# A two-block transformer kernel: ScalarE instead of GpSimd rounds a few weight panels, and a sum of squares is folded in three additions

## The chip, the cores and the metric

The kernel runs on one core of a Trainium2 chip. The metric is the device time of one execution in microseconds. Three executions of the kernel before took 1812.67, 1813.88 and 1814.19 us; their median, 1813.88 us, is the time before.

## The reference, cut to what matters

The program computes two different transformer blocks one after the other, in fp32, for 256 tokens of width 1024 (and, in the first block, 256 context tokens). The change lies in the second block, which has two layers, and at the end of the first block that leads into it. Cut to what is computed there:

```
h = rms_norm(h) * final_norm_w            # end of the first block
for l in range(2):
    u    = rms_norm(h) * attn_norm[l]
    proj = u @ w_in[l]                    # 1024 x 7424; values come first
    ...                                   # three kinds of attention, gated
    h    = h + merged @ w_out[l]
    m    = relu(rms_norm(h) * mlp_norm[l] @ w_mlp_in[l]) ** 2    # 1024 x 4096
    h    = h + m @ w_mlp_out[l]
```

## The kernel before, in words

**Panels.** All weights come from HBM as a stream of panels of 128 x 2048 numbers, 1 MB each. SyncE loads panel after panel into the four slots of `landing`. An fp32 product is made of three products of rounded numbers: a panel is split into a high part `whi` (the panel rounded by writing it in the format fp32r) and a low part `wlo` (panel minus high), and so are the activations (`xhi`, `xlo`). TensorE multiplies high by high, high by low, and low by high. `whi` and `wlo` have two slots each, so the high of panel g waits until TensorE has read the high of panel g-2 (`hi_used`) and VectorE has made the low of g-2 (`lo_done`). Panels are numbered within a layer: 0 to 29 are the input projection, then the branches, the output projection, 16 MLP panels from `O_MIN`, and 16 of the second MLP weight.

**Who makes what.** The low is always made by VectorE, in two halves (`low_half`, L791). The high is made by GpSimd (`high`, L704 to L707: a small first instruction and two halves), or by ScalarE (`weights_high`, L1823: two halves) for the panels in the tuple `ACT_HIGH`, in which before stand 7 to 28 of a layer, the last two of the output projection, and `O_MIN`. `layer_high(l, i)` is ScalarE's call for panel i of layer l. TensorE starts a panel when both halves of its high are there (`highs_in`), and starts its last pass when the low is there (`lows_in`).

**Order.** Each engine runs one list of instructions in the order in which the program is written; engines wait for each other by semaphores. Nothing is planned at run time.

**Boundaries.** Between two stages stands a boundary: the new h is summed, split and squared. `boundary(j)` is written for ScalarE (highs of h, L1734, and squares of four blocks, L1738 and L1741) and for VectorE (h, the lows of h, L878, and the low of the next stage's panel 0). The four blocks of squares are added up by VectorE (`fold`, L895 to L898), then by TensorE with a matrix of ones (`boundary_sums`, L2440, which gives `summed`), and ScalarE takes the inverse root (`boundary_rms`, L1716 and L1717; in layer 0 `first_rms` and one more step of VectorE, after which `inv_done` follows). j is 0 at the entry of layer 0's projection, 2 at that of layer 1's, and 1 and 3 at the MLPs. At j = 0 there are two sets of squares.

**TensorE around the change.** Layer 0 runs projection panels 0, 1, 2, then `boundary_sums(0)`, then panel 3, within which `turn_rstd` (L2937) turns the inverse roots for the values. Layer 1 runs panels 0 and 1, then `boundary_sums(2)`, panel 2, `turn_rstd`, and panel 3. An MLP runs panels 0 and 1, `boundary_sums`, then panel 2; panel 3 waits until VectorE has added the two halves of panel 1's result (`both_halves`, L1653), which frees its PSUM banks. Behind that addition stands `rectified` (L1659).

**ScalarE around the change.** At the head of a layer ScalarE does the boundary's highs and squares, then waits for `summed` and takes the root, then waits for `proj_turned` (`turn_rstd`) and copies the turned roots (`token_rstd`, L2061), and then takes the values out of PSUM as panels finish (`projected`, L2081, L2078). It does so in each layer in this order:

```
boundary(...)                                     # highs of h, squares
boundary_rms(2 * l, step)                         # layer 0: first_rms()
act.wait_ge(proj_turned, at(proj_turned, l, 1))
a.activation(token_rstd[:], ...).then_inc(token_set, 1)
for i in range(N_HEADS):                          # projected(i), layer_high(l, i + 2), ...
```

Of the kernel before, what the change touches and what calls it, by code (L numbers as in the profile page):

```python
# [20 lines left out]
ALU = mybir.AluOpType  # L21
# [196 lines left out]
def build(nc, stream, xT, ctxT, vec1, vec2, lbrow, hyw, mats, tabs, masks, posemb, hyc, window, zT, spectra, out):  # L218
    with ExitStack() as ctx:
# [181 lines left out]
        N_FIRST = 8  # L401
        ACT_HIGH = (*range(7, 29), O_OUT + 2, O_OUT + 3, O_MIN)
        WIN_HIGH = tuple(range(N_FIRST + 8, N_FIRST + 15))
# [163 lines left out]
        def at(s, l, c, base=0):  # L567
            return l * per[s.name] + (base + c)
# [119 lines left out]
        def _(pool):  # L688
# [53 lines left out]
            def highs(begin, end):  # L742
                whole = -(-begin // UNROLL)
                for g in range(begin, whole * UNROLL):
                    high(g, g % SLOTS, g // SLOTS)
                with pool.Fori(whole, end // UNROLL) as i:
                    for j in range(UNROLL):
                        high(i * UNROLL + j, j, i)
                for g in range(end - end % UNROLL, end):
                    high(g, g % SLOTS, g // SLOTS)  # L750
# [13 lines left out]
        def _(dve):  # L764
# [126 lines left out]
            def fold(j, n=1):  # L891

                dve.wait_ge(sq_done, 22 + 4 * j + 4)
                for sq in squares_of[:n]:
                    v.tensor_tensor(sq[:, 0], sq[:, 0], sq[:, 1], ALU.add)  # L895
                    step(v.tensor_tensor(sq[:, 2], sq[:, 2], sq[:, 3], ALU.add))
                    step(v.tensor_tensor(sq[:, 0], sq[:, 0], sq[:, 2], ALU.add))
                    last = v.tensor_tensor(sq[:, 0, 0:T], sq[:, 0, 0:T], sq[:, 0, T:], ALU.add)  # L898
                last.then_inc(folded, 1)
# [485 lines left out]
            for l in range(LAYERS):  # L1385
# [280 lines left out]
                def low_min(i):  # L1666
                    low(first[0] + i, (first[1] + i) % SLOTS)
                low_min(1)
                fold(2 * l + 1)
                both_halves(0, 0)  # L1670
                low_min(2)
# [25 lines left out]
        def _(act):  # L1697
# [28 lines left out]

            def boundary(j):
# [22 lines left out]
                high(3)  # L1750
                for b in range(1 if j == 0 else 2, 4):
                    square(b)
# [298 lines left out]
            act.wait_ge(final_set, 1)  # L2051
            boundary(0)

            for l in range(LAYERS):
                link[0], link[1] = l, 0
                if l == 0:
                    first_rms()
                else:
                    boundary_rms(2 * l, step)
                act.wait_ge(proj_turned, at(proj_turned, l, 1))  # L2060
                a.activation(token_rstd[:], ps[:, 1, 0:2 * TT], ACT.Identity).then_inc(token_set, 1)  # L2061
# [58 lines left out]

                for i in range(N_HEADS):
                    if i < N_VALUES:
                        projected(i)
                    if i == 14:
                        head_swap(4)
                    if i + 2 in ACT_HIGH:
                        layer_high(l, i + 2)
# [102 lines left out]

                log_exp()
                boundary(2 * l + 1)
                mfirst = layer_panel(l, O_MIN)

# [24 lines left out]
                if l < LAYERS - 1:  # L2259
                    boundary(2 * l + 2)  # L2260
                assert link[1] == per["act_link"], link[1]
# [3 lines left out]
        def _(pe):  # L2265
# [45 lines left out]

            def wide_panel(g, s, b0):
                highs_in(g)
                for k in range(KD):
# [618 lines left out]
            for l in range(LAYERS):  # L2933
# [10 lines left out]
                def proj(i):  # L2944
# [9 lines left out]
                    elif i < N_VALUES:  # L2954
                        last = panel(g, s, token(opened(halves_of(j)), 0, COLS),
                                     within=turn_rstd if l == 0 and i == 3 else None,
# [170 lines left out]
                def up(i, g, s):  # L3127
# [6 lines left out]
                    elif isinstance(i, int) and i == N_MIN - 1:  # L3134
                        last = last_panel(g, s, halves_apart(b0, 0), T, outs_lo=halves_apart(b0, 1))
                    else:
                        last = wide_panel(g, s, b0)
                    last.then_inc(panel_used, 1)
# [108 lines left out]
```

## Time and profile before

| | |
|---|---|
| median of three executions | 1813.88 us |
| profiled execution, its own time | 1814.63 us |
| span of the profiled execution (first to last instruction) | 1812.8 us |
| TensorE (PE) matmuls busy | 1786.9 us, 99% |
| VectorE (DVE) busy | 1255.6 us, 69% |
| ScalarE (ACT) busy | 521.8 us, 29% |
| GpSimd (POOL) busy | 509.2 us, 28% |
| mean granted TensorE clock | 0.999 |

Times in the profile count from the first instruction. TensorE's matmuls overlap: one starts every 0.12 us (256 columns) while the profile gives each about 0.28 us, so TensorE's busy time hides short gaps, and a gap is better read from the starts of the instructions. The entry of layer 0's projection lies at 907 to 945 us, its MLP's at 1178 to 1206, the entry of layer 1's projection at 1358 to 1390, and its MLP's at 1624 to 1650.

### The profile page before, as it was taken

The numbers are of one execution on the slowest core, as the hardware profiler recorded it, in microseconds if no ns is written. First come the engines' busy times: TensorE is split into PE (matmuls) and PEld (weight loads), VectorE is DVE, ScalarE is ACT, GpSimd is POOL, SyncE is SP. The second block draws the span as 40 slices with busy tenths as digits, with TensorE's granted clock in tenths as the row PEclk, the third lists the DMA queues.
The fourth block names the chain that finished last, engine by engine and source line by source line (L and its number), as shares of the span: only waits on it lengthen the run. The fifth ranks groups of instructions, "written<-read, shape, count | busy, mean of one in ns | idle before, by whom it ended". The sixth has DMA issues, their size and how long they took to land.

```text
span 1812.8 us, 30044 instructions
## 1 busy us (share of the span) xinstructions
PE 1786.9 (99%) x11832; PEld 1601.6 (88%) x11832; DVE 1255.6 (69%) x1660; ACT 521.8 (29%) x882; POOL 509.2 (28%) x568
## 2 busy tenths in 40 slices
PE   7999999999999999999999999999999999999999
PEld 4777777888999979888999999988899999998888
DVE  6657564336348787788697976886658896787665
ACT  3000001003123422322145545432113554542210
POOL 2221211221234014444340002364433000336442
PEclk9999999999999999999999999999999999999999
DMA  9347774321333424455544433445555443445552
GB/s 376 140 160 301 268 260 153 121 93 50 116 142 137 156 95 162 165 189 204 189 166 178 163 140 123 180 166 192 200 185 186 163 150 130 148 156 194 193 193 93
DMA packets 45197, 307.06 MB, mean 169 GB/s; under 512 B 5536, under 2 KB 6048, under 8 KB 8736
## 3 DMA queue, kind: packets, MB, share of 16 engines
q1 hardware_dynamic: 41200, 293.71, 44.6%
q10 hardware_dynamic: 3888, 11.78, 1.8%
q8 instruction: 82, 1.34, 0.3%
q14 instruction: 27, 0.22, 0.0%
HBM read 302.33 MB, written 3.15 MB: 169 GB/s over the span
## 4 chain that ended last, share of the span: by engine, by line
PE 91%; DVE 6%; ACT 1%; issue 1%; DMA 0%; ACTq 0%; POOL 0%; DVEq 0%; POOLq 0%
PE ps L2289 45%; PE ps L2337 12%; PE ps L2316 8%; PE ps L2377 7%; PE ps L2383 4%; DVE wlo L791 2%; PE ps L2359 1%; PE ps L2363 1%; PE ps L2360 1%; PE ps L3002 1%; PE ps L2553 1%; PE ps L3026 1%; DVE xparts L878 1%; PE ps L2822 1%; PE ps L3012 1%
## 5 line engine op out<-in xcount | busy, mean ns | idle before, releaser
L791 DVE TENSOR_TENSOR wlo<-landing,whi 128x1024 fp32r<-128x1024 f32 (+1 forms) x482 | 604.8, 1290 | 231.3 <-PE ps L2337 75.3
L2289 PE MATMUL ps<-xparts,whi 128*128 128x256 f32 (+1 forms) x3232 | 494.9, 310 | 2.1 <-ACT xparts L1771 2.1
L2289 PEld LDWEIGHTS ps<-xparts,whi 128*128 128x128 f32 x3232 | 442.1, 191 | 41.7 <-issue 7.5
L704 POOL TENSOR_TENSOR whi<-landing,ones 128x16 fp32r<-128x16 f32 x182 | 85.3, 469 | 1265.7 <-PE ps L2289 705.0
L2289 PE MATMUL ps<-xparts,wlo 128*128 128x256 f32 (+1 forms) x2368 | 347.6, 299 | 0.8 <-DVE wlo L791 0.6
L2289 PEld LDWEIGHTS ps<-xparts,wlo 128*128 128x128 f32 x2368 | 320.4, 191 | 18.9 <-DVE wlo L791 1.6
L706 POOL TENSOR_SCALAR whi<-landing 128x1008 fp32r<-128x1008 f32 x182 | 210.8, 1158 | 0.0
L707 POOL TENSOR_SCALAR whi<-landing 128x1024 fp32r<-128x1024 f32 x182 | 206.8, 1136 | 0.0
L2316 PE MATMUL ps<-xparts,whi 128*128 128x512 f32 x752 | 180.0, 391 | 1.8 <-DVE ws L1653 1.8
L2316 PEld LDWEIGHTS ps<-xparts,whi 128*128 128x128 f32 x752 | 138.3, 188 | 29.1 <-DVE ws L1653 2.2
L2337 PE MATMUL ps<-xparts,whi 128*128 128x256 f32 (+1 forms) x960 | 155.0, 319 | 0.0
L2337 PEld LDWEIGHTS ps<-xparts,whi 128*128 128x128 f32 x960 | 138.2, 190 | 13.7 <-issue 0.8
L2377 PE MATMUL ps<-xparts,whi 128*128 128x512 f32 x592 | 141.4, 391 | 0.1
L1810 ACT ACTIVATE xparts<-big 128x512 fp32r (+3 forms) x66 | 45.9, 697 | 329.2 <-PE ps L2383 176.0
L1823 ACT ACTIVATE whi<-landing 128x1024 fp32r<-128x1024 f32 x114 | 114.2, 1051 | 55.3 <-PE ps L2289 26.8
L2377 PEld LDWEIGHTS ps<-xparts,whi 128*128 128x128 f32 x592 | 108.8, 188 | 21.4 <-DVE xparts L807 0.3
L1920 ACT ACTIVATE big<-ps 128x512 f32<-128x512 f32 x22 | 13.1, 597 | 239.6 <-PE ps L2289 239.5
L1096 DVE TENSOR_TENSOR big<-big,ps 128x512 f32<-128x512 f32 x22 | 15.1, 687 | 95.3 <-ACT big L1920 95.3
L2337 PE MATMUL ps<-xparts,wlo 128*128 128x256 f32 (+1 forms) x480 | 79.5, 318 | 0.0
L2383 PEld LDWEIGHTS ps<-xparts,wlo 128*128 128x128 f32 x592 | 75.9, 191 | 2.9
L2383 PE MATMUL ps<-xparts,wlo 128*128 128x256 f32 x592 | 76.8, 283 | 0.0
L2337 PEld LDWEIGHTS ps<-xparts,wlo 128*128 128x128 f32 x480 | 69.9, 191 | 6.2
(320 smaller groups left out, 1980.9 us busy)
## 6 DMA issues: line engine op xcount, KB each, us to landing
landing<-in_stream SPq DMA_DIRECT2D x248, 1024.0 KB, 4.8
ws<-in_stream SPq DMA_DIRECT2D x25, 1024.0 KB, 4.9
big<-in_stream SPq DMA_DIRECT2D x4, 1024.0 KB, 5.9
spectra<-big ACTq DMA_DIRECT2D x8, 256.0 KB, 4.3
ws<-spectra ACTq DMA_DIRECT2D x2, 1024.0 KB, 4.7
ws<-in_tabs ACTq DMA_DIRECT2D x1, 1280.0 KB, 6.8
h<-in_xT ACTq DMA_DIRECT2D x1, 1024.0 KB, 5.4
ws<-in_ctxT SPq DMA_DIRECT2D x1, 1024.0 KB, 7.4
```

The source lines that it names most:

```text
L704: pool.tensor_tensor(hi[:, 0:FIRST], panel[:, 0:FIRST], ones[:, 0:FIRST], ALU.mult)
L706: pool.tensor_scalar(hi[:, FIRST:half], panel[:, FIRST:half], 1.0, 0.0, ALU.mult, ALU.add).then_inc(hi_done, 1)
L707: pool.tensor_scalar(hi[:, half:n], panel[:, half:n], 1.0, 0.0, ALU.mult, ALU.add).then_inc(hi_done, 1)
L791: ins = v.tensor_tensor(part(wlo[:, s % 2]), part(panel), part(whi[:, s % 2]).bitcast(F32), ALU.subtract)
L878: v.scalar_tensor_tensor(xlo[:, k, 0:T], h[:, k], gain(k), xhi[:, k, 0:T].bitcast(F32), ALU.mult, ALU.subtract).then_inc(norm_lo, 1)
L1810: a.activation(ahi[:, j, :, 0:t], src(i + skip), ACT.Identity).then_inc(act_hi, 1)
L1823: a.activation(hi[:, c], panel[:, c], ACT.Identity).then_inc(act_whi, 1)
L2289: ins = mm(out, a, b, start=first and opens and k == ks[0], stop=last and k == ks[-1], skip_group_check=True)
L2316: last = mm(ps[:, b0 + c].rearrange("p (n t) -> p n t", t=T), whi[:, s % 2, k * COLS + c * P:k * COLS + (c + 1) * P], xparts[:, :, k, 0:T] ...
L2337: ins = mm(out, w[:, s % 2, c], x[:, r % 2, k, 0:t], start=opens_all and opens and k == 0, stop=ends and k == ROWK - 1, skip_group_check=True)
L2377: ins = mm(ps[:, j].rearrange("p (n t) -> p n t", t=T), whi[:, s % 2, k * D + j * P:k * D + (j + 1) * P], xparts[:, :, r % 2 * ROWK + k, 0 ...
L2383: ins = mm(ps[:, j, 0:T], wlo[:, s % 2, k * D + j * P:k * D + (j + 1) * P], ahi[:, r % 2, k, 0:T], start=False, stop=False, skip_group_che ...
```

## The change

ScalarE makes the highs of four more panels of each layer: 1, 2 and 3 of the projection and the second MLP panel (`O_MIN + 1`). GpSimd leaves them out; VectorE and TensorE wait for ScalarE's semaphore there. The calls stand in ScalarE's list at these places: panel 1 of a projection in the boundary before it, behind the last highs of h and ahead of the remaining squares; panels 2 and 3 in layer 0 ahead of `first_rms`, in layer 1 behind `boundary_rms` and behind the copy of `token_rstd`; the MLP panel behind its boundary. `fold` makes three additions per set instead of four, the first of them over twice the length. In the MLP `both_halves(0, 0)` comes ahead of `fold` instead of behind it. `highs` of GpSimd also learns to run a short range without a loop.

```
-        ACT_HIGH = (*range(7, 29), O_OUT + 2, O_OUT + 3, O_MIN)
+        ACT_HIGH = (1, 2, 3, *range(7, 29), O_OUT + 2, O_OUT + 3, O_MIN, O_MIN + 1)
...
 # VectorE, fold
-                    v.tensor_tensor(sq[:, 0], sq[:, 0], sq[:, 1], ALU.add)
-                    step(v.tensor_tensor(sq[:, 2], sq[:, 2], sq[:, 3], ALU.add))
-                    step(v.tensor_tensor(sq[:, 0], sq[:, 0], sq[:, 2], ALU.add))
+                    step(v.tensor_tensor(sq[:, 0:2], sq[:, 0:2], sq[:, 2:4], ALU.add))
+                    step(v.tensor_tensor(sq[:, 0], sq[:, 0], sq[:, 1], ALU.add))
                     last = v.tensor_tensor(sq[:, 0, 0:T], sq[:, 0, 0:T], sq[:, 0, T:], ALU.add)
...
 # VectorE, MLP
                 low_min(1)
+                both_halves(0, 0)
                 fold(2 * l + 1)
-                both_halves(0, 0)
...
 # ScalarE, boundary(j, behind_highs)
                 high(3)
+                behind_highs()
                 for b in range(1 if j == 0 else 2, 4):
                     square(b)
...
-            boundary(0)
+            boundary(0, lambda: layer_high(0, 1))
             for l in range(LAYERS):
                 if l == 0:
+                    layer_high(0, 2)
+                    layer_high(0, 3)
                     first_rms()
                 else:
                     boundary_rms(2 * l, step)
+                    layer_high(l, 2)
                 act.wait_ge(proj_turned, at(proj_turned, l, 1))
...
                 for i in range(N_HEADS):
+                    if i == 0 and l:
+                        layer_high(l, 3)
                     if i < N_VALUES:
                         projected(i)
...
                 boundary(2 * l + 1)
+                layer_high(l, O_MIN + 1)
...
                 if l < LAYERS - 1:
-                    boundary(2 * l + 2)
+                    boundary(2 * l + 2, lambda: layer_high(l + 1, 1))
```

## Rows read from the trace of the kernel before

**Rows 1.** The page, busy time, share of the span and instructions of each engine.

```profile
PE 1786.9 (99%) x11832; PEld 1601.6 (88%) x11832; DVE 1255.6 (69%) x1660; ACT 521.8 (29%) x882; POOL 509.2 (28%) x568
```

**Rows 2.** Waits of PE: who waited for whom, us in total, times, longest.

```profile
PE ps L2440 <- DVE big L898: 1.9, 2, 1.8
...
PE ps L2316 <- DVE ws L1653: 1.8, 2, 0.9
```

**Rows 3.** Windows: stretch, length, busy (count) PE PEld DVE ACT POOL, PEclk, DMA, GB/s.

```profile
722.76:725.10 2.34, 0.27 (x3) 0.01 (x1) 1.29 (x4) 1.46 (x4) 1.28 (x1) 1.00 0.00 0
...
931.74:935.15 3.41, 3.41 (x14) 3.05 (x13) 2.43 (x3) 1.46 (x4) 0.00 (x0) 0.50 0.17 24
```

**Rows 4.** Timeline of PE, layer 0's entry: start, length, instruction, count, idle before and releaser.

```profile
913.36 0.64 PE L2289 MATMUL ps<-wlo,xparts 128*128 128x256 f32 x4
914.30 1.34 PE L2289 MATMUL ps<-whi,xparts 128*128 128x256 f32 x8 [0.30 <-DVE xparts L878]
...
927.80 1.96 PE L2289 MATMUL ps<-wlo,xparts 128*128 128x256 f32 x15
931.53 1.90 PE L2440 MATMUL ps<-big,ones 128*128 128x256 f32 x4 [1.76 <-DVE big L898]
```

**Rows 5.** Timelines of DVE, ACT and POOL in the same stretch.

```profile
923.50 1.51 DVE L895 TENSOR_TENSOR big<-big 128x512 f32<-128x512 f32 x1
...
927.56 0.69 DVE L895 TENSOR_TENSOR big<-big 128x512 f32<-128x512 f32 x1
...
914.75 0.62 ACT L1738 ACTIVATE big<-h 128x512 f32<-128x512 f32 x1
...
916.08 0.62 ACT L1738 ACTIVATE big<-h 128x512 f32<-128x512 f32 x1
...
922.46 2.00 POOL L706 TENSOR_SCALAR whi<-landing 128x1008 fp32r<-128x1008 f32 x1
...
927.93 0.39 POOL L704 TENSOR_TENSOR whi<-landing,ones 128x16 fp32r<-128x16 f32 x1 [2.02 <-PE ps L2289]
```

**Rows 6.** ACT's line L1823 from 900 to 1420 us: ns min/median/max.

```profile
L1823 ACT ACTIVATE whi<-landing x56: 1039/1050/1063, 947.7 to 1414.8; 128x1024 fp32r<-128x1024 f32 x56
```

**Rows 7.** Waits at layer 0's MLP entry, 1180 to 1206 us.

```profile
ACT ws L2237 <- PE ps L2289: 3.2, 1, 3.2
...
PEld ps L2289 <- DVE wlo L791: 0.3, 1, 0.3
```

**Rows 8.** Timelines of PE and DVE at layer 0's MLP entry.

```profile
1197.41 2.07 PE L2289 MATMUL ps<-xparts,wlo 128*128 128x256 f32 x16
1200.37 3.92 PE L2316 MATMUL ps<-xparts,whi 128*128 128x512 f32 x16 [0.89 <-DVE ws L1653]
...
1178.16 1.22 DVE L791 TENSOR_TENSOR wlo<-landing,whi 128x1024 fp32r<-128x1024 f32 x1
...
1196.49 3.22 DVE L791 TENSOR_TENSOR wlo<-landing,whi 128x1024 fp32r<-128x1024 f32 x2
```

**Rows 9.** Timeline of PE at the entry of layer 1's projection.

```profile
1372.47 2.08 PE L2289 MATMUL ps<-wlo,xparts 128*128 128x256 f32 x16
1374.71 0.70 PE L2440 MATMUL ps<-big,ones 128*128 128x256 f32 x2 [0.16 <-DVE big L898]
1375.06 4.18 PE L2289 MATMUL ps<-whi,xparts 128*128 128x256 f32 x32
...
1381.09 0.60 PE L2937 MATMUL ps<-ones,rstd 1*128 1x2 f32 x4
1381.62 4.10 PE L2289 MATMUL ps<-whi,xparts 128*128 128x256 f32 x32
```

**Rows 10.** Timeline of ACT at the entry of layer 1's projection.

```profile
1375.45 0.47 ACT L1716 ACTIVATE rstd<-ps,eps 128x256 f32<-128x256 f32 x1 [9.82 <-PE ps L2440]
1375.95 0.42 ACT L1717 ACTIVATE rstd<-rstd 128x256 f32<-128x256 f32 x1
...
1381.93 0.84 ACT L2081 ACTIVATE ws<-ps,token_rstd 128x256 f32<-128x256 f32 x2
```

More of the change, by code:

```diff
@@ L401, in build @@
         N_FIRST = 8
-        ACT_HIGH = (*range(7, 29), O_OUT + 2, O_OUT + 3, O_MIN)
+        ACT_HIGH = (1, 2, 3, *range(7, 29), O_OUT + 2, O_OUT + 3, O_MIN, O_MIN + 1)
         WIN_HIGH = tuple(range(N_FIRST + 8, N_FIRST + 15))
@@ L743, in highs @@
                 whole = -(-begin // UNROLL)
+                if whole >= end // UNROLL:
+                    for g in range(begin, end):
+                        high(g, g % SLOTS, g // SLOTS)
+                    return
                 for g in range(begin, whole * UNROLL):
@@ L894, in fold @@
                 for sq in squares_of[:n]:
-                    v.tensor_tensor(sq[:, 0], sq[:, 0], sq[:, 1], ALU.add)
-                    step(v.tensor_tensor(sq[:, 2], sq[:, 2], sq[:, 3], ALU.add))
-                    step(v.tensor_tensor(sq[:, 0], sq[:, 0], sq[:, 2], ALU.add))
+                    step(v.tensor_tensor(sq[:, 0:2], sq[:, 0:2], sq[:, 2:4], ALU.add))
+                    step(v.tensor_tensor(sq[:, 0], sq[:, 0], sq[:, 1], ALU.add))
                     last = v.tensor_tensor(sq[:, 0, 0:T], sq[:, 0, 0:T], sq[:, 0, T:], ALU.add)
@@ L1666, in low_min @@
                 def low_min(i):
-                    low(first[0] + i, (first[1] + i) % SLOTS)
+                    low(first[0] + i, (first[1] + i) % SLOTS, layer_made(l, O_MIN + i))
                 low_min(1)
+                both_halves(0, 0)
                 fold(2 * l + 1)
-                both_halves(0, 0)
                 low_min(2)
@@ L1725, in norm_rms, with boundary @@
                 rms(rstd[:, n % 2], ps[:, bank, 0:T], D, 0, step).then_inc(rstd_done, 1)
-            def boundary(j):
+            def boundary(j, behind_highs=lambda: None):
                 gain = boundary_gain(j)
@@ L1750, in boundary @@
                 high(3)
+                behind_highs()
                 for b in range(1 if j == 0 else 2, 4):
@@ L2051, in _ @@
             act.wait_ge(final_set, 1)
-            boundary(0)
+            boundary(0, lambda: layer_high(0, 1))
             for l in range(LAYERS):
@@ L2056, in _ @@
                 if l == 0:
+                    layer_high(0, 2)
+                    layer_high(0, 3)
                     first_rms()
@@ L2059, in _ @@
                     boundary_rms(2 * l, step)
+                    layer_high(l, 2)
                 act.wait_ge(proj_turned, at(proj_turned, l, 1))
@@ L2121, in _ @@
                 for i in range(N_HEADS):
+                    if i == 0 and l:
+                        layer_high(l, 3)
                     if i < N_VALUES:
@@ L2125, in _ @@
                         head_swap(4)
-                    if i + 2 in ACT_HIGH:
+                    if i > 1 and i + 2 in ACT_HIGH:
                         layer_high(l, i + 2)
@@ L2232, in _ @@
                 boundary(2 * l + 1)
+                layer_high(l, O_MIN + 1)
                 mfirst = layer_panel(l, O_MIN)
@@ L2259, in _ @@
                 if l < LAYERS - 1:
-                    boundary(2 * l + 2)
+                    boundary(2 * l + 2, lambda: layer_high(l + 1, 1))
                 assert link[1] == per["act_link"], link[1]
@@ L2310, in halves_apart, with wide_panel @@
                 return [(ps[:, b0 + c, half * T:(half + 1) * T], half == 0) for c in range(2)]
-            def wide_panel(g, s, b0):
-                highs_in(g)
+            def wide_panel(g, s, b0, made=None):
+                highs_in(g, made)
                 for k in range(KD):
@@ L2954, in proj @@
                     elif i < N_VALUES:
-                        last = panel(g, s, token(opened(halves_of(j)), 0, COLS),
+                        last = panel(g, s, token(opened(halves_of(j)), 0, COLS), made=layer_made(l, i),
                                      within=turn_rstd if l == 0 and i == 3 else None,
@@ L3136, in up @@
                     else:
-                        last = wide_panel(g, s, b0)
+                        last = wide_panel(g, s, b0, layer_made(l, O_MIN + i) if isinstance(i, int) else None)
                     last.then_inc(panel_used, 1)
```

## The prediction

> **What bounds the kernel now.** I began with the page's row of busy times: TensorE's matmuls cover 99% of the span [rows 1]. The other engines are filled to 69% at most, so making one of them faster gives nothing by itself; a change can win only where TensorE stands still, and lose only where it is made to. So the second view was the waits of TensorE: behind the first block almost nothing is left but 1.9 us for `fold` and 1.8 us for `both_halves` (two times 0.9) [rows 2]. The third view, the timelines at the boundaries, gives the true gaps, from starts, since a listed end overlaps the next start by about 0.16 us. At layer 0's entry 15 matmuls of 0.12 us from 927.80 leave TensorE free at 929.60, and the sums start at 931.53: a gap of 1.93 us. Before it, 4 matmuls from 913.36 end at 913.84 and the next starts at 914.30: 0.46 us for the lows of h [rows 4]. The fourth view, windows with the granted clock, shows a cost that no list of waits has: after the gap of 1.93 us the clock stands at 0.50, that is 1.2 GHz, from 931.74 to 935.15 us; half of that stretch, 1.7 us, is lost. After a gap of 2.34 us at 722.76 it stayed at 1.00 [rows 3]. So a gap of this size may or may not cost the clock.
>
> **Part 1, layer 0's entry: a gain.** The fold is slow there because GpSimd works beside it: its first addition takes 1.51 us while GpSimd's L706 takes 2.00; the same addition alone takes 0.69 [rows 5]. After the change GpSimd has no work until panel 4. ScalarE's list is then: panel 1's high from 914.75 (where its second square starts now), three blocks of squares at 1.33 us each (914.75 to 916.08), panel 2's high [rows 5]. A half of a high takes 1.05 us, two about 2.0 [rows 6], so panel 2's high is done at 914.75 + 2.0 + 4.0 + 2.0 = 922.75; TensorE wants it 48 matmuls before 929.60, at 923.84, less the 0.46 that it gains, and so just gets it. VectorE's low of panel 2 (1.22 for a half that runs alone [rows 8]) ends at 924.1, where the fold began at 923.50 before [rows 5]. One set of the fold is an addition of twice the length (between 0.69 and 1.38; I take 1.2), one of 0.7, and one of half that length, 0.4: 2.3 us, twice 4.6, to 928.7. GpSimd begins panel 4 at 927.93 less TensorE's gain of 0.46, 927.5 [rows 5], so the last 1.2 us go at half speed: 929.9. TensorE is ready at 929.60 - 0.46 = 929.14. A gap of 0.8 is left of 0.46 + 1.93 = 2.39, and a gap that short I expect to keep the clock: gain 1.6 + 1.7 = 3.3 us. Bounds: 0.5 (only the lows' gap goes) to 4.1 (all of it).
>
> By the Trainium skill, "SBUF — State Buffer", section "Who interferes with whom", VectorE with two SBUF inputs and GpSimd exclude each other: the later one waits for the whole instruction of the other. Here both are stretched to about double instead of one standing still, so the trace agrees that they exclude each other, not that one loses all. By the page the fold would end some 0.8 us later than I take it, an estimate, and the gap left would be 1.6.
>
> **Part 2, the MLP's entry, twice: a gain.** TensorE's two gaps are 0.3 us for the low of panel 0 (0.3 in layer 0 [rows 7]; the trace has the same once more in layer 1's MLP, at 0.2) and 1.05 us for `both_halves` of panel 1: 16 matmuls from 1197.41 end at 1199.33, the next starts at 1200.37 [rows 8]. The first goes: VectorE's lows of h are no longer shared with GpSimd's panel 1. The second is a chain on VectorE: fold, two lows, `rectified`, and of these the last two lows took 3.22 us, 1.61 each beside GpSimd's 2.00 [rows 8]; one that runs alone takes 1.22 [rows 8]. I take it that GpSimd's round beside them falls earlier, beside the fold, whose end has room: that is an estimate, from the order of the lists; moving `both_halves(0)` ahead of the fold changes only their order, and the fold then ends nearer to TensorE's sums. I take 1.1 per layer of 1.35 and 1.25, 2.2 in all; bounds 0.5 (the first gap alone) to 2.6. ScalarE's two added instructions of 1.05 us [rows 6] stand in a wait of 3.2 us that it has there for TensorE's first MLP panel [rows 7], and cost nothing; without that wait they would cost their 2.1 us of ScalarE's time ahead of `both_halves(0)`.
>
> **Part 3, layer 1's entry: a gain of 0.6, and two new waits.** The gap before the sums, 1374.71 - (1372.47 + 16 x 0.12) = 0.32 us [rows 9], goes, and so does another 0.3 of the kind of [rows 7]: 0.6 us. But the places of the calls differ from layer 0's. Panel 2's high stands behind `boundary_rms`, which waits for `summed`, and TensorE runs panel 2 straight after it has made those sums: 32 matmuls from 1375.06 [rows 9]; GpSimd had the panel ready. Now TensorE must wait until ScalarE has taken logarithm (1375.45) and exponential (1375.95, 0.42) [rows 10] and rounded both halves: the next instruction starts at 1376.3, just before the exponential's listed end, and 2.0 on [rows 6] it is 1378.3. TensorE's 32 matmuls begin at 1375.06 but take 4.18 instead of 32 x 0.12 + 0.16 = 4.00 [rows 9], so the sums end at about 1375.24. New gap: 3.1 us. Queued behind ScalarE's waiting root are panel 2's high, and behind that VectorE's low of panel 2 and GpSimd's panel 4; none is late after TensorE's own delay. The load queue waits for VectorE's lows, so loads shift by what TensorE shifts. Bounds of this gap: 2.0 (the two halves alone) to 3.5.
>
> Panel 3's high stands behind the copy of the turned roots, which waits for `turn_rstd`, and that comes on TensorE right after panel 2 and right before panel 3. Today ScalarE starts its next instruction at 1381.93 [rows 10]; there the high goes in, ending at 1383.95, and TensorE, which starts panel 3 at 1381.62 now [rows 9], starts at 1384.0: 2.4 us, bounds 2.0 to 2.6. ScalarE's values come later by 2.0 as well, but TensorE asks for them a panel later still. Nothing gives the 5.5 us back: TensorE has no gap behind this but the MLP's.
>
> Either gap can cost the clock too, 1.7 us each as at 931.74 [rows 3]. Sizes do not decide it (1.93 lost it, 2.34 did not). The first is longer than both: I take the loss there and none at the second; bounds 0 to 3.4.
>
> The Trainium skill, "TensorE: Matmul & The Clock Gate", section "What's actually happening", says that the gate's time runs free of the kernel, so that the same gap may cost the clock in one execution and not in the next. The two gaps of [rows 3] agree; by it the kernel before too would have executions 1.7 us shorter than others.
>
> **The sum.** -3.3 - 2.2 - 0.6 + 3.1 + 2.4 + 1.7 = +1.1 us. The profiled execution took 1814.63 us (span 1812.8, and 1.8 around it), so 1815.7 on its scale; it is 0.75 above the median, 1813.88, on whose scale the forecast is 1815.0: no change that can be measured, since 0.2% (3.6 us) is about what a measurement of this kernel can tell from none.
>
> **The rivals.** A: both new gaps cost the clock. For: both are longer than the one that did; against: 2.34 us did not. Price +1.7: 1816.7. [...] B: neither does, and the gains come whole at layer 0. Price -1.7 and -0.8: 1812.5. C: TensorE does not wait in layer 1, because ScalarE is not held (the change would then do what layer 0's does). Against: the lists of ScalarE and TensorE as written, and the 9.82 us that ScalarE stands before its root today [rows 10]. Price: the 7.2 us go, 1807.8, faster by 0.33%. D, on the other side: ScalarE is late with panel 2 at layer 0's entry. It has 8 us of work from 914.75 where GpSimd did the panel beside the squares; if its high comes 1.1 us later than I count, TensorE waits for the high, the fold ends 1 us later, and the gap comes back near the old size with the clock: 2.8 of the 3.3 us are not gained. For: the slack is only 0.6 us (923.8 - 0.46 - 922.75); against: every duration in that sum is steady [rows 6]. Price +2.8: 1817.8, slower by 0.22%.
>
> **How the numbers follow.** Chances: forecast 0.41, A 0.26, B 0.10, C 0.09, D 0.14. Faster by over 0.2% is C and a rest of surprises, 0.10. Slower is D and a little of A with a gain missing, 0.17. The rest, 0.73, is no change. The range reaches from below B to above D, 1810.5 to 1818.5; C is left out, and both clock losses together with both gains at their lower bounds.
>
> **What would show it.** In the profile after: the timeline of ScalarE at layer 1's entry must show L1716, L1717, then two L1823, and TensorE's panel 2 starting only behind them, about 3 us behind its sums; then L2061, two L1823, and panel 3 about 2.4 us behind `turn_rstd`. The waits of TensorE must name ScalarE's L1823. At layer 0's entry the gap before L2440 must be under 1 us and the clock 1.00; at the MLP the gap before panel 3 must be under 0.4. Wrong would be: no wait of TensorE for L1823 (C), a gap of 1.5 us or more before layer 0's sums (D), or a time outside the range.

## The result and the profile after

The kernel after has a median of 1818.77 us over 15 executions (1816.2 to 1820.48 without one disturbed execution, which is left out of all that follows; mean of the 14, 1818.3); the kernel before, run beside it, 1814.05 (1812.67 to 1815.34). The ratio is 1.0021, 95% interval 1.0014 to 1.0028: slower by about 0.2%, at the edge of what was called no change. The forecast was 1815.0. On its own scale the ratio gives 1813.88 x 1.0021 = 1817.7, inside the range; the median itself lies 0.3 above the range's upper end.

The profiled execution took 1818.77, its span 1816.8. First the page's busy times, to be read beside [rows 1], then TensorE's waits, beside [rows 2].

```profile
PE 1787.9 (98%) x11832; PEld 1603.8 (88%) x11832; DVE 1244.4 (68%) x1655; ACT 537.5 (30%) x898; POOL 475.2 (26%) x544
```

```profile
PE ps L2299 <- ACT whi L1827: 5.2, 2, 2.9
...
PE ps L2326 <- DVE ws L1656: 0.8, 2, 0.4
...
PE ps L2299 <- ACT xparts L1737: 0.4, 1, 0.4
...
PE ps L2947 <- DVE rstd L1430: 0.3, 1, 0.3
```

The matmuls of a panel, L2289 before, are L2299 now, the MLP's L2316 is L2326, the sums' L2440 is L2450, `weights_high`'s L1823 is L1827. The 1.9 us for `fold` are gone, the two `both_halves` have gone from 1.8 to 0.8, and a line is new that names ScalarE's highs: two waits, 5.2 us, as much as all that was won elsewhere (the account below). They stand at layer 1's entry, in TensorE's timeline (beside [rows 9]) and ScalarE's (beside [rows 10]):

```profile
1371.42 0.59 PE L2450 MATMUL ps<-big,ones 128*128 128x256 f32 x2
1374.92 5.41 PE L2299 MATMUL ps<-whi,xparts 128*128 128x256 f32 x32 [2.90 <-ACT whi L1827]
1380.17 2.08 PE L2299 MATMUL ps<-wlo,xparts 128*128 128x256 f32 x16
1382.17 0.60 PE L2947 MATMUL ps<-ones,rstd 1*128 1x2 f32 x4
1385.07 5.20 PE L2299 MATMUL ps<-whi,xparts 128*128 128x256 f32 x30 [2.30 <-ACT whi L1827]
```

```profile
1372.05 0.47 ACT L1719 ACTIVATE rstd<-ps,eps 128x256 f32<-128x256 f32 x1 [7.12 <-PE ps L2450]
1372.56 0.42 ACT L1720 ACTIVATE rstd<-rstd 128x256 f32<-128x256 f32 x1
1372.88 1.99 ACT L1827 ACTIVATE whi<-landing 128x1024 fp32r<-128x1024 f32 x2
1382.82 0.17 ACT L2068 ACTIVATE token_rstd<-ps 128x4 f32<-128x4 f32 x1 [7.95 <-PE ps L2947]
1383.02 2.00 ACT L1827 ACTIVATE whi<-landing 128x1024 fp32r<-128x1024 f32 x2
```

ScalarE stands 7.12 us before its root with panel 2's high queued behind it, then does root and high one after the other while TensorE stands. The same happens with panel 3's high behind the copy of the turned roots. TensorE's 32 matmuls then take 5.41 us where they took 4.18 [rows 9], though they are the same: the clock. The windows with the granted clock (beside [rows 3]; the clock stands ahead of the two DMA columns) show three stretches at 0.50, of the length of the one at 931.74 before, and 1.00 at layer 0's sums:

```profile
725.99:729.40 3.41, 3.41 (x19) 3.41 (x18) 3.41 (x10) 2.28 (x5) 0.00 (x0) 0.50 0.00 0
...
1374.52:1377.93 3.41, 3.01 (x14) 3.01 (x15) 1.79 (x2) 0.35 (x1) 0.00 (x0) 0.50 0.18 26
...
1384.76:1388.18 3.42, 3.11 (x14) 3.11 (x15) 3.05 (x6) 1.08 (x4) 0.00 (x0) 0.50 0.15 19
931.00:934.40 3.40, 3.40 (x29) 3.35 (x28) 3.08 (x3) 1.49 (x4) 1.68 (x1) 1.00 0.02 5
```

**Where the 4.0 us came from.** Both programs issue the same 11832 matmuls in the same order, so one matmul can be followed through both traces, and the change of its distance from the span's start is the account:

| stretch, matmul at its end (start before, start after) | predicted | measured |
|---|---|---|
| up to 725.09 (725.02 after) | 0 | -0.07 |
| clock after the first block's end, to 745.09 (746.18) | 0 | +1.17 |
| layer 0's entry, to 949.97 (948.26) | -3.3 | -2.82 |
| MLP 0, to 1358.05 (1355.46) | -1.1 | -0.87 |
| layer 1's entry up to the sums, 1374.71 (1371.42) | -0.6 | -0.70 |
| gap before panel 2, 1375.06 (1374.92) | +3.1 | +3.15 |
| clock behind it, to 1381.09 (1382.17) | +1.7 | +1.22 |
| gap before panel 3, 1381.62 (1385.07) | +2.4 | +2.38 |
| clock behind it, to 1388.05 (1392.85) | 0 | +1.34 |
| MLP 1, to the end | -1.1 | -0.80 |
| sum | +1.1 | +4.00 |

### The profile page after: what moved, and what is told of

Read it like the earlier page. It is cut to its first block, busy times and chain, and to the rows that moved or that the text cites. A ratio compares the mean times of both kernels' runs of the same rounds, so it can differ in the third digit from the quotient of the medians.

```text
span 1816.8 us, 30003 instructions
## 1 busy us (share of the span) xinstructions
PE 1787.9 (98%) x11832; PEld 1603.8 (88%) x11832; DVE 1244.4 (68%) x1655; ACT 537.5 (30%) x898; POOL 475.2 (26%) x544
## 3 DMA queue, kind: packets, MB, share of 16 engines
q8 instruction: 82, 1.34, 0.3%
HBM read 302.33 MB, written 3.15 MB: 168 GB/s over the span
## 4 chain that ended last, share of the span: by engine, by line
PE 93%; DVE 4%; ACT 2%; DMA 1%; issue 1%; ACTq 0%; DVEq 0%
PE ps L2299 46%; PE ps L2347 12%; PE ps L2326 8%; PE ps L2387 7%; PE ps L2393 4%; DVE wlo L795 1%; PE ps L2369 1%; PE ps L2373 1%; PE ps L2370 1%; PE ps L3012 1%; PE ps L2563 1%; PE ps L3036 1%; PE ps L2832 1%; PE ps L3022 1%; PE ps L3111 1%
## 5 line engine op out<-in xcount | busy, mean ns | idle before, releaser
L2299 PE MATMUL ps<-xparts,whi 128*128 128x256 f32 (+1 forms) x3232 | 496.1, 310 | 2.1 <-ACT xparts L1775 2.1
L2299 PEld LDWEIGHTS ps<-xparts,whi 128*128 128x128 f32 x3232 | 443.6, 191 | 41.5 <-issue 7.5
L704 POOL TENSOR_TENSOR whi<-landing,ones 128x16 fp32r<-128x16 f32 x174 | 70.1, 403 | 1303.6 <-PE ps L2299 791.2
L2299 PE MATMUL ps<-xparts,wlo 128*128 128x256 f32 (+1 forms) x2368 | 347.5, 299 | 1.0 <-DVE wlo L795 1.0
L2299 PEld LDWEIGHTS ps<-xparts,wlo 128*128 128x128 f32 x2368 | 320.4, 191 | 18.9 <-DVE wlo L795 1.7
L706 POOL TENSOR_SCALAR whi<-landing 128x1008 fp32r<-128x1008 f32 x174 | 199.5, 1147 | 0.0
L707 POOL TENSOR_SCALAR whi<-landing 128x1024 fp32r<-128x1024 f32 x174 | 199.5, 1146 | 0.0
L2326 PE MATMUL ps<-xparts,whi 128*128 128x512 f32 x752 | 180.0, 391 | 0.8 <-DVE ws L1656 0.8
L2326 PEld LDWEIGHTS ps<-xparts,whi 128*128 128x128 f32 x752 | 138.3, 188 | 28.1 <-DVE ws L1656 1.2
L1827 ACT ACTIVATE whi<-landing 128x1024 fp32r<-128x1024 f32 x130 | 130.1, 1051 | 55.5 <-PE ps L2299 27.4
```

Of the source, the lines that this page charges most:

```text
L704: pool.tensor_tensor(hi[:, 0:FIRST], panel[:, 0:FIRST], ones[:, 0:FIRST], ALU.mult)
L706: pool.tensor_scalar(hi[:, FIRST:half], panel[:, FIRST:half], 1.0, 0.0, ALU.mult, ALU.add).then_inc(hi_done, 1)
L707: pool.tensor_scalar(hi[:, half:n], panel[:, half:n], 1.0, 0.0, ALU.mult, ALU.add).then_inc(hi_done, 1)
L1827: a.activation(hi[:, c], panel[:, c], ACT.Identity).then_inc(act_whi, 1)
L2299: ins = mm(out, a, b, start=first and opens and k == ks[0], stop=last and k == ks[-1], skip_group_check=True)
L2326: last = mm(ps[:, b0 + c].rearrange("p (n t) -> p n t", t=T), whi[:, s % 2, k * COLS + c * P:k * COLS + (c + 1) * P], xparts[:, :, k, 0:T] ...
```

## The experiments

One reading serves all of them. Each execution gives its span and its mean granted clock, and a stretch at half speed takes 3.41 / 2 / 1812 = 0.0009 off that mean, so its third decimal counts such stretches, called falls of the clock from here on: one in the profile before (0.999), three in the one after (0.997), none in that of `e1_ahead` (1.000). The price of one comes from `e1_ahead`'s eleven executions: four at 1.000 have spans of 1807.2 to 1807.9 (mean 1807.5), seven at 0.999 of 1808.6 to 1809.3 (mean 1808.9): 1.4 us. The same step is 1.1 to 1.4 us in the other runs with three or more executions on each side, but 0.6 in `e5_oldfold`, and 1.25 per fall in the kernel after; 1.2 to 1.4 is used below. Counted so, the kernel after has 2.4 falls per execution (4 executions with one, 3 with two, 4 with three, 3 with four), before 1.0 (74 executions run beside the experiments: 12 with none, 48 with one, 14 with two).

The kernel before, run beside each group of experiments, had medians of 1814.27 (`e1_ahead`, `e2_panel2`, `e3_gpsimd_keeps`, `e4_filled`), 1814.18 (`e4b_filled`, `e5_oldfold`, `e7_better`, `e8_fold_only`) and 1814.08 (`e6_oldorder`, `e9_better_sq`, `e10_mlp_gps`). Times compared below are means. The three groups ran on three chips, on which the kernel before had means of 1814.4, 1814.3 and 1814.1; a difference of 0.3 between runs of two groups says nothing.

**Layer 1's two waits.** In `e1_ahead` both highs stand ahead of the root:

```
 # ScalarE, entry of layer 1
-                    boundary_rms(2 * l, step)
                     layer_high(l, 2)
+                    layer_high(l, 3)
+                    boundary_rms(2 * l, step)
...
-                    if i == 0 and l:
-                        layer_high(l, 3)
```

> The changed kernel with one thing moved: in layer 1 ScalarE makes the highs of panels 2 and 3 ahead of boundary_rms, as layer 0 does ahead of first_rms. Theory (order): the loss sits in layer 1's entry alone, where TensorE waits 3.2 and 2.4 us for two highs that stand behind ScalarE's waits for the sums and for turn_rstd, and the clock falls after each gap (2.5 us in all). Both gaps and both falls go: about 8 us under the changed kernel, 1809 to 1811 us, 3 to 5 us under the kernel before, ratio about 0.998. No wait of TensorE for L1827 is left at 1370 to 1390. Rival (load): ScalarE and the stream of panels are simply too slow for four panels more per layer, whatever their order; then TensorE waits as long, only elsewhere (later highs, projected, the squares), and the time stays at 1817 to 1819.

Median 1810.7 (1809.22 to 1811.35, 11 executions), ratio to before 0.9978 (0.9969 to 0.9987). TensorE's timeline there has no gap left, and the 32 matmuls are back at 4.18 us:

```profile
1370.76 0.59 PE L2449 MATMUL ps<-big,ones 128*128 128x256 f32 x2
1371.00 4.18 PE L2298 MATMUL ps<-whi,xparts 128*128 128x256 f32 x32
1375.02 2.08 PE L2298 MATMUL ps<-wlo,xparts 128*128 128x256 f32 x16
1377.03 0.60 PE L2946 MATMUL ps<-ones,rstd 1*128 1x2 f32 x4
1377.56 4.10 PE L2298 MATMUL ps<-whi,xparts 128*128 128x256 f32 x32
```

The two calls' places cost 1818.3 - 1810.4 = 7.9 us; all else in the change gains 4.0 on before (1810.4 against 1814.4).

`e2_panel2` moves panel 2's high alone:

```
-                    boundary_rms(2 * l, step)
                     layer_high(l, 2)
+                    boundary_rms(2 * l, step)
```

> As e1_ahead, but only panel 2's high is moved ahead of boundary_rms in layer 1; panel 3's stays behind the copy of token_rstd. Theory (order): the gap of 3.2 us and its fall of the clock go, the gap of 2.4 us stays, with a fall of the clock or not: 2.4 to 3.8 us over e1_ahead, 1812 to 1814.5 us, at the kernel before. Rival (clock alone counts, the gaps would be caught up later): only 1.3 us over e1_ahead. Rival (load): as the changed kernel, 1817 to 1819.

Median 1813.62 (1813.21 to 1814.87, 11), ratio 0.9998 (0.9989 to 1.0007). Panel 2 starts without a wait; the second gap stays as it was (1380.58 - 1377.68 less the usual 0.53 = 2.37 us), and costs the clock:

```profile
1377.68 0.60 PE L2947 MATMUL ps<-ones,rstd 1*128 1x2 f32 x4
1380.58 5.40 PE L2299 MATMUL ps<-whi,xparts 128*128 128x256 f32 x32 [2.30 <-ACT whi L1827]
```

```profile
1380.20:1383.60 3.40, 3.02 (x14) 3.02 (x15) 3.12 (x6) 1.15 (x4) 0.00 (x0) 0.51 0.13 19
```

None of its eleven executions has a clock of 1.000: six at 0.999, five at 0.998, 1.45 falls each against 0.64 of `e1_ahead`. The gap and 0.81 falls at 1.2 to 1.4 us make 2.37 + 1.0 to 1.1, or 3.4 to 3.5, and 1813.9 - 1810.4 is 3.5.

`e4_filled` and `e4b_filled` leave the highs where the change put them and give TensorE matmuls with the ones to do in both gaps, whose results nothing reads:

```
 # TensorE, layer 1; n, m = 13, 10 in e4_filled, 6, 4 in e4b_filled
+                def fill(n):
+                    for _ in range(n):
+                        mm(ps[:, 3, 0:T], ones[:], squares_of[0][:, 0, 0:T], start=True, stop=True)
...
                         boundary_sums(2 * l)
+                        fill(n)
...
                         turn_rstd()
+                        fill(m)
```

> The changed kernel with TensorE's two gaps in layer 1 filled: behind boundary_sums(2) 13, behind turn_rstd 10 matmuls of a matrix of ones with the folded squares, into a PSUM bank that nobody reads then. They add no use and about 0.22 us each at 2.4 GHz, which the gaps hold. Theory (two separate costs, gap and clock): the waits for ScalarE stay as long but the granted clock stays at 1.00 behind them, so 2.3 to 2.8 us under the changed kernel, 1815 to 1816. Rival (no separate cost: what looks like the clock is the chain behind the gaps): as the changed kernel or slower, 1817 to 1819.

Median 1820.34 (1819.73 to 1822.25, 5), ratio 1.0035 (1.0021 to 1.0048). The 13 and 10 matmuls show as 26 and 20 instructions that take 5.8 and 4.6 us, longer than the gaps: they delayed the panels themselves, so this run tells nothing of the clock's price. The next was made to fit.

> e4_filled with fewer matmuls: each of its matmuls of ones took 0.43 us (two records of 0.215), twice what was reckoned, so 13 and 10 overfilled the gaps. Now 6 (2.6 us of the gap of 3.2) and 4 (1.7 us of 2.4). Theory (two separate costs, gap and clock): the waits for ScalarE end where they did, the clock stays at 1.00 behind them, 2.3 to 2.8 us under the changed kernel (1818.3 us, mean of its runs): 1815.3 to 1816.2. Rival (no separate cost): 1817.5 to 1819.

Median 1816.31 (1814.92 to 1816.7, 11), ratio 1.001 (1.0001 to 1.0019). TensorE's panels start no sooner, and the clock behind the gaps stays at 1.00 (timeline, then windows):

```profile
1372.51 2.75 PE L2989 MATMUL ps<-big,ones 128*128 128x256 f32 x12
1375.58 4.09 PE L2299 MATMUL ps<-whi,xparts 128*128 128x256 f32 x32 [0.32 <-ACT whi L1827]
...
1382.04 1.99 PE L2989 MATMUL ps<-big,ones 128*128 128x256 f32 x8
1384.41 4.09 PE L2299 MATMUL ps<-whi,xparts 128*128 128x256 f32 x32 [0.38 <-ACT whi L1827]
```

```profile
1377.90:1381.30 3.40, 3.40 (x30) 3.40 (x29) 0.00 (x0) 0.00 (x0) 1.49 (x3) 1.00 0.76 308
1384.00:1387.50 3.50, 3.12 (x26) 3.09 (x26) 3.15 (x6) 1.18 (x4) 0.00 (x0) 1.00 0.15 19
```

So gap and clock are two costs. With work in the gaps the falls per execution are 0.73, as `e1_ahead`'s 0.64, where the kernel after has 2.4; the time is 2.25 us under after's and 5.7 over `e1_ahead`'s, of which the gaps are 3.15 + 2.37 = 5.5. And after less `e1_ahead`, 7.9, is 5.5 for the gaps and (2.4 - 0.64) falls at 1.2 to 1.4 us, 2.1 to 2.5, for the clock: 7.6 to 8.0.

**Layer 0's entry: which part gains?** `e3_gpsimd_keeps` returns panels 1 to 3 of both layers to GpSimd, and leaves the fold, the order and the MLP panel as changed:

```
-        ACT_HIGH = (1, 2, 3, *range(7, 29), O_OUT + 2, O_OUT + 3, O_MIN, O_MIN + 1)
+        ACT_HIGH = (*range(7, 29), O_OUT + 2, O_OUT + 3, O_MIN, O_MIN + 1)
...    # and the six layer_high calls for these panels are gone
```

> The changed kernel with projection panels 1, 2 and 3 of both layers left to GpSimd, as before; ScalarE's MLP panel, the fold in three additions and the order in the MLP stay. Theory (order): no new wait in layer 1, and the MLP's gaps are shorter by 0.75 us each; the fold at layer 0's entry runs beside GpSimd and ends late, though one addition less per set may cut its gap of 1.9 us by 0.3 to 1: 1.8 to 3 us under the kernel before, 1811 to 1812.5. Rival (the gain sits in the MLP panel and the fold alone, the projection's panels give nothing): the same as e1_ahead. If the projection's panels on ScalarE are worth what the changed kernel's trace shows at layer 0's entry (3 us) and layer 1's (0.3), this run stays 2 to 3 us over e1_ahead.

Median 1811.53 (1810.41 to 1811.86, 11), ratio 0.9982 (0.9973 to 0.9991): 0.8 us over `e1_ahead`, where the theory wanted 2 to 3. ScalarE's making of the projection's highs, the change's first words, is worth 0.8 us with its calls well placed. `e8_fold_only` is the kernel before with the fold in three additions, and nothing else:

```
-                    v.tensor_tensor(sq[:, 0], sq[:, 0], sq[:, 1], ALU.add)
-                    step(v.tensor_tensor(sq[:, 2], sq[:, 2], sq[:, 3], ALU.add))
-                    step(v.tensor_tensor(sq[:, 0], sq[:, 0], sq[:, 2], ALU.add))
+                    step(v.tensor_tensor(sq[:, 0:2], sq[:, 0:2], sq[:, 2:4], ALU.add))
+                    step(v.tensor_tensor(sq[:, 0], sq[:, 0], sq[:, 1], ALU.add))
```

> The kernel before with the fold in three additions and nothing else. Theory (at layer 0's entry the fold ends last, and a gap short enough keeps the clock): the gap of 1.93 us there falls to about 0.9, as in e3_gpsimd_keeps, and the clock stays at 1.00: 2 to 2.8 us under before; the MLP's gaps stay: 1811.3 to 1812.3. Rival (three additions of the same number of elements take as long beside GpSimd; what e3_gpsimd_keeps won came from the MLP panel): within 0.7 us of before, 1813.5 to 1814.5.

Median 1813.06 (1812.11 to 1814.43, 11), ratio 0.9993 (0.9984 to 1.0002): 1.2 us by the means, under the 2 expected, and by the interval not apart from before. The sums do come 1.0 us sooner (a wait of 0.77, where [rows 2] has 1.8), and no fall stands behind them in this profile. But some 14 us later TensorE, now early, stands 0.5 us (by the starts) for panel 4's low, which it did not before; and the falls per execution went from 1.04 to 0.55 only, so that half a fall was won, not a whole one.

```profile
927.99 2.08 PE L2288 MATMUL ps<-wlo,xparts 128*128 128x256 f32 x16
930.84 1.13 PE L2439 MATMUL ps<-big,ones 128*128 128x256 f32 x4 [0.77 <-DVE big L897]
...
945.73 2.18 PE L2288 MATMUL ps<-xparts,wlo 128*128 128x256 f32 x16 [0.36 <-DVE wlo L791]
```

`e5_oldfold` is `e1_ahead` with these lines the other way round, the fold in four additions:

> e1_ahead with the fold in four additions as before. Theory (ScalarE's highs take GpSimd away from the fold, so at the projections' entries either form ends in time): the fold of four ends before TensorE's sums there, no gap and no fall of the clock at layer 0's entry, within 0.7 us of e1_ahead: 1810.4 to 1811.4. Rival (the fold in three is what gains): the gap before layer 0's sums is back at 1 us or more, and with it perhaps the clock's fall: 1812 to 1813.5.

Median 1810.86 (1810.14 to 1813.38, 11), ratio 0.9984 (0.9975 to 0.9993), 0.6 over `e1_ahead`. Its sums follow panel 2 without a wait (16 matmuls from 928.75, the sums at 930.67, as 928.75 + 16 x 0.12). What it has over `e1_ahead` stands elsewhere, by the starts: 0.75 and 0.76 us before the MLPs' panel 3, where `e1_ahead` has 0.56 and 0.58, and 0.56 before `turn_rstd` in layer 0, where `e1_ahead` has 0.42. So either part alone brings the gap under 1 us, and with GpSimd away the shorter fold is not needed at this place.

**The MLP's entry.** `e10_mlp_gps` returns the second MLP panel to GpSimd in `e1_ahead`, `e6_oldorder` puts `both_halves(0, 0)` back behind the fold there:

```
 # e10_mlp_gps
-        ACT_HIGH = (1, 2, 3, *range(7, 29), O_OUT + 2, O_OUT + 3, O_MIN, O_MIN + 1)
+        ACT_HIGH = (1, 2, 3, *range(7, 29), O_OUT + 2, O_OUT + 3, O_MIN)
...
-                layer_high(l, O_MIN + 1)
...
 # e6_oldorder
-                both_halves(0, 0)
                 fold(2 * l + 1)
+                both_halves(0, 0)
```

> e1_ahead with one part undone: the second MLP panel's high is GpSimd's again, in both layers. It sizes Part 2 by itself. Theory (what the two profiles show): with GpSimd's panel beside VectorE's lows of h, the MLP's two gaps come back (0.3 and about 1.0 instead of 0 and 0.56); 0.77 us per layer, 1.5 in all: 1811.9 (1811.4 to 1812.4) against e1_ahead's mean of 1810.4. Rival: the order of both_halves and the shorter fold did it, not the engine of the panel: then no more than 0.4 over e1_ahead, 1810.8 or less.

> e1_ahead with one part undone: in the MLP both_halves(0, 0) stands behind the fold again, as before the change. Theory (Part 2 of the prediction): the order alone is worth little, since the same instructions stand between TensorE's panel 0 and panel 3 either way; within 0.6 us of e1_ahead, 1809.8 to 1811.0 on its scale of 1810.4 (mean), and TensorE's MLP gap for both_halves stays at 0.4 to 0.8. Rival: the order is what makes the MLP's entry shorter, because the fold's end is early enough and the earlier addition frees a low's slot: then both MLP gaps grow back to about 1.0 and the time is 1 us over e1_ahead, 1811.4 or more.

`e10_mlp_gps`: median 1811.71 (1810.71 to 1812.52, 11), ratio 0.9986 (0.9977 to 0.9995), 1.3 over `e1_ahead`, which ran on another chip (1.6, if each is taken against the kernel before on its own chip). The waits for `both_halves` are back at 1.7 us, and by the starts a gap of 0.28 for a low at layer 0's MLP:

```profile
PE ps L2324 <- DVE ws L1656: 1.7, 2, 0.8
```

`e6_oldorder`: median 1810.19 (1809.27 to 1811.01, 10), ratio 0.9977 (0.9968 to 0.9987), 0.3 under `e1_ahead`: the order is worth nothing that can be seen. The engine of the panel did most of it, not the order; the shorter fold has 0.2 us at each MLP (`e5_oldfold`).

**A version that beats both.** What `e1_ahead` leaves of gaps in the stretches of this change is 0.58, 0.42 and 0.59 us at layer 0's entry and 0.56 and 0.58 at the MLPs; all but the first have lows of VectorE ahead of them that are stretched beside GpSimd. `e7_better` gives ScalarE the next panel too:

```
-        ACT_HIGH = (1, 2, 3, *range(7, 29), O_OUT + 2, O_OUT + 3, O_MIN, O_MIN + 1)
+        ACT_HIGH = (1, 2, 3, 4, *range(7, 29), O_OUT + 2, O_OUT + 3, O_MIN, O_MIN + 1, O_MIN + 2)
...
                     layer_high(0, 3)
+                    layer_high(0, 4)
                     first_rms()
...    # layer 1, in the loop over panels
+                    if i == 0 and l:
+                        layer_high(l, 4)
...    # MLP
                 half(0, 0)
+                layer_high(l, O_MIN + 2)
                 boundary_rms(2 * l + 1, step)
```

> e1_ahead, and ScalarE makes two highs more per layer: panel 4 of the projection (layer 0: ahead of first_rms; layer 1: ahead of the first values) and the third MLP panel (ahead of boundary_rms). Theory (VectorE's lows and scales beside GpSimd are what makes the gaps left, 0.42 and 0.59 us at layer 0's entry and 0.56 at each MLP): most of these go, 1 to 2 us under e1_ahead, 1808.5 to 1809.7. Rival (ScalarE has no room left for them; first_rms or the root comes late): TensorE waits for inv_done at turn_rstd, 1811 to 1813.

Median 1807.62 (1807.1 to 1808.12, 5), ratio 0.9964 (0.9951 to 0.9978): 2.9 under `e1_ahead`, more than the 1 to 2 expected. Four of the gaps are gone, 2.15 us by the starts, and these five executions have 0.2 falls each against 0.64, another 0.5 to 0.6; at the MLP the two lows take 2.38 us, where they took 4.03 after, and panel 3 follows at once:

```profile
1187.42 2.38 DVE L795 TENSOR_TENSOR wlo<-landing,whi 128x1024 fp32r<-128x1024 f32 x2
```

```profile
1193.26 2.07 PE L2302 MATMUL ps<-xparts,wlo 128*128 128x256 f32 x16
1195.18 3.93 PE L2329 MATMUL ps<-xparts,whi 128*128 128x512 f32 x16
```

The last gap, TensorE's wait for ScalarE's last highs of h, `e9_better_sq` takes away by a later first square:

```
 # ScalarE, boundary(j, behind_highs)
-                if j == 0:
-                    square(0)
                 high(3)
                 behind_highs()
-                for b in range(1 if j == 0 else 2, 4):
+                for b in range(0 if j == 0 else 2, 4):
```

> e7_better with one more step: at layer 0's entry the first block of squares stands behind the last highs of h and panel 1's high, not ahead of them. In e7_better's profile the one gap left there is 0.59 us, TensorE waiting for ScalarE's last highs of h (L1737). Theory: these highs come earlier by the block of squares (1.3 us), the gap goes, and nothing else is late: 0.5 us under e7_better, 1807.0 (1806.6 to 1807.4) against its mean of 1807.54. Rival: VectorE's lows of h set the same moment and the gap only changes its releaser, or panel 2's high ends later behind four blocks of squares and the fold with it: no gain, or 0.5 us more, 1807.5 to 1808.2.

Median 1807.78 (1807.57 to 1808.03, 5), ratio 0.9965 (0.9951 to 0.9979). The gap did go: matmul by matmul, the trace gains 0.58 us on `e7_better`'s at that place, and nothing else is late. The time did not follow, because all five executions have a clock of 0.999, against one in five of `e7_better`'s; in the profile the fall stands at 725.92, behind the gap at the first block's end that both programs have alike. The two ran on different chips, so whether that is chance is open. Both beat the kernel before and the kernel after; between them nothing is decided.

## Why the prediction came out as it did

**The new waits: right, to the tenth.** Both came where the lists of ScalarE and TensorE put them, 3.15 and 2.38 us against 3.1 and 2.4. What would show it is there word for word: root, exponential, two highs; the copy, two highs; TensorE's waits naming the line. Rivals C, that TensorE would not wait, and B, that the clock would hold, are out.

**The clock: the step that failed.** I took one loss of 1.7 us at the first gap, none at the second, because a gap of 2.34 us before had kept its clock [rows 3]. The profile shows the loss at both (rival A), and `e2_panel2`, with the 2.37-us gap alone, has 0.8 falls per execution more than `e1_ahead`. One quiet gap in one profiled execution was not evidence on a gap of another place; the same gap at 722.76 lost the clock in the profile after, and in seven of the thirteen profiles of this case. That is the part of the account that the change doesn't own: +1.17 us at the first block's end, where nothing was changed. Nor was the one fall in the profile before evidence that layer 0's entry always has it. The prediction counted it back whole; but the kernel before has 1.0 falls per execution and `e1_ahead`, which has the same gap at the first block's end and none over 0.6 us at layer 0's entry, 0.64, so that by the difference only four or five in ten executions lost the clock there. Over all executions the kernel after has 2.4 - 1.0 = 1.4 falls more, 1.7 to 2.0 us, where the prediction had a net of nothing (-1.7 at layer 0, +1.7 at layer 1): of the 3 us between 1.1 and the measured 4.1 (1818.3 against 1814.2), about two are this.

The price of a fall was off the other way. The one at 931.74 did take 1.7 us: the distance between the two traces goes from -1.03 at the sums' first matmul to -2.73 at the end of that stretch. Those of the profile after took 1.2 to 1.3. In such a stretch a panel's matmuls start 0.21 us apart (14 in 3.01 us at 1374.52), not twice the usual 0.12 (29 in 3.40 us at 931.00), so that each loses 0.09 us and 14 of them 1.3; and each of the two stretches begins ahead of its panel (1374.52 against 1374.92, 1384.76 against 1385.07), where there is nothing to lose. The one at 725.99, full of matmuls, took 1.45 by its end, of which 0.3 came back at a short wait at 731 that the trace before has and the one after has not. The sums of [rows 4], on unrounded numbers, did take twice as long (starts 0.43 apart instead of 0.21 after), which made that fall dearer.

By the Trainium skill, "TensorE: Matmul & The Clock Gate", section "Why this matters for your kernels", idle gaps between bursts of matmuls are to be avoided for the clock's sake from a length on that lies between those of the two gaps here. The loss at the first gap agrees, and so does `e4b_filled`, with 2.25 us from work in two gaps that end no sooner; the loss at the second, and before the one behind the 1.93 us of layer 0's entry [rows 3], show that shorter gaps can cost it too.

**Layer 0's entry: the gain came, -2.82 against -3.3, but not as worked out.** Of the 2.82, 1.70 is the fall that this one profile before has there; the gaps gave 1.1, where I had 1.6. The sums wait no longer: the fold ends at 929.80 and TensorE comes at 930.49, where I had 0.8 us of gap left. GpSimd starts panel 4 only at 928.88 and hardly touches the fold, which takes 2 x (1.22 + 0.69 + 0.43):

```profile
927.40 1.22 DVE L899 TENSOR_TENSOR big<-big 128x1024 f32<-128x1024 f32 x1
928.65 0.69 DVE L900 TENSOR_TENSOR big<-big 128x512 f32<-128x512 f32 x1
929.37 0.43 DVE L901 TENSOR_TENSOR big<-big 128x256 f32<-128x256 f32 x1
929.72 4.03 DVE L795 TENSOR_TENSOR wlo<-landing,whi 128x1024 fp32r<-128x1024 f32 x2
```

What I did not ask is what GpSimd meets instead. Its panel 4 now lies beside the two lows behind the fold, 4.03 us where they took 2.35 alone before (the row below), and `turn_rstd` waits for the root behind them (0.41 us by the starts), and panel 4's lows bring 0.6 to 0.7 us more some 10 us later. `e7_better`, where ScalarE does panel 4, has neither gap. VectorE's two lows at this place before:

```profile
931.39 2.35 DVE L791 TENSOR_TENSOR wlo<-landing,whi 128x1024 fp32r<-128x1024 f32 x2
```

The gap for the lows of h did not go either: it is 0.59 us, and waits for ScalarE's last highs, as `e9_better_sq` shows by taking it away. Rival D, ScalarE late with panel 2, did not happen: TensorE has no wait for a high there.

**The MLP's entry: mis-sized, 0.87 and 0.80 against 1.1 each.** The gap for the low of panel 0 went, that for `both_halves` went from 1.05 to 0.55, not under 0.4, as the prediction had it among its signs. GpSimd's round did move to the fold, as I took it (its second addition takes 1.41 instead of 0.69), but the next round stands beside the two lows ahead of `rectified`, and they take more than before (3.22 [rows 8]), not less:

```profile
1188.41 1.41 DVE L900 TENSOR_TENSOR big<-big 128x512 f32<-128x512 f32 x1
1189.85 0.43 DVE L901 TENSOR_TENSOR big<-big 128x256 f32<-128x256 f32 x1
1190.20 4.03 DVE L795 TENSOR_TENSOR wlo<-landing,whi 128x1024 fp32r<-128x1024 f32 x2
```

The row holds two lows; the first by itself takes 2.05 us from 1190.20, the second ends with the row. GpSimd's halves beside them:

```profile
1189.88 1.30 POOL L706 TENSOR_SCALAR whi<-landing 128x1008 fp32r<-128x1008 f32 x1
1191.15 2.01 POOL L707 TENSOR_SCALAR whi<-landing 128x1024 fp32r<-128x1024 f32 x1
```

The Trainium skill, "SBUF — State Buffer", section "Who interferes with whom", has VectorE and GpSimd shut each other out. The trace agrees, and more closely than the prediction said of it: the ends take turns, GpSimd's at 1191.18, VectorE's at 1192.25, GpSimd's at 1193.16, VectorE's at 1194.23. Each is 0.9 to 1.1 us behind the other engine's, about what one takes alone (1.22 for a low [rows 8], a median of 1.03 for GpSimd's L706 before). So a length of 2.0 holds the wait for the other engine's instruction, and is no slower work. The fold of [rows 5] shows the same: GpSimd's L706 ends at 924.46, the addition of 1.51 us 0.55 later, at 925.01. A panel taken from GpSimd frees VectorE only until GpSimd's next panel. That the lows' length is the cause, `e10_mlp_gps` (1.3 us back with GpSimd's panel) and `e7_better` (both gaps gone) show.

**The rest.** Layer 1's entry up to the sums gave -0.70 for -0.6. Of the 4.1 us by the means, the gaps alone make 2.0 (the account's 4.0, less its clock terms 1.17 + 1.22 + 1.34, plus the 1.7 that the fall at 931.74 took before by the same account) and the clock 1.7 to 2.0; 0.1 to 0.4 stay open, and so does where executions with four falls have their fourth, since none of them was profiled. That the time on the forecast's own scale, 1817.7, still lies in the range is luck: the range reached so far up for rival D (1817.8), which did not happen.

## What to carry to other kernels

When work is moved to an idle engine, its place in that engine's list decides more than its length: here the same two calls ahead of the engine's own wait, and not behind it, turn 4 us of loss into 4 us of gain. Price a gap of TensorE with its clock as two costs, and take the second from several executions (the mean clock of each), never from one. And when an engine is relieved, look for what it does next and beside whom.

## What had not been expected

- That some executions of the kernel before would be a fall shorter than others was expected, at 1.7 us; they are (12 of 74 without a fall, 48 with one), by 1.3. Not expected was that a fall or two explain most of the difference between executions. They fall into steps by their mean clock: spans of 1807.2 to 1807.9 at 1.000 and 1808.6 to 1809.3 at 0.999 in `e1_ahead`, and four steps in the kernel after (1814.2 to 1815.1, 1815.4 to 1815.8, 1816.8 to 1817.6, 1818.2 to 1818.5). Within one of these steps they differ by 0.3 to 0.9 us.
- One unchanged gap of 2.33 us at 722.7 loses the clock in some executions and not in others, while the gap of 2.37 us at layer 1's entry lost it in both profiles that have it. Size alone does not tell; what does is open.
- A matmul of unrounded numbers with the ones, 256 columns, shows as two instructions and takes 0.44 to 0.46 us (5.77 / 13 and 4.58 / 10 in `e4_filled`), where a panel's takes 0.12: what is put into a gap has to be sized by that.
